# Attention heads of the second block: one output instruction per pair of heads, side transposes in two PSUM banks, an earlier weight split on GpSimd

### What is the reference?

```python
def second_block(x, ...):
    alpha = (2 * DEPTH_2) ** 0.25
    for l in range(DEPTH_2):                      # 2 layers
        x = _layer_norm(alpha * x + 0.5 * _swiglu(x, ...), ...)
        mix = _token_mixers(x, w_in[l], ..., w_out[l], l)
        x = _layer_norm(alpha * x + mix, ...)
        x = _layer_norm(alpha * x + 0.5 * _swiglu(x, ...), ...)
    return x

def _token_mixers(h, w_in, ...):
    a, b, c, d = jnp.split(h @ w_in, [...], axis=-1)
    o_a = _mixer_window(a, sink, slopes[:WIN_HEADS])        # 4 heads, bias and sink
    o_b = _mixer_mla(b, ...)                                # 4 heads, q and k from latents, rotary part
    o_c = _mixer_axial(c, ax_q_norm, ax_k_norm)             # 4 heads, no bias
    o_d = _mixer_diff(d, ...)                               # 4 heads of two halves:
    #   w = softmax(s0) - lam * softmax(s1); o = w @ v; o = rms_norm(o) * (1 - lam_init)
    return jnp.concatenate([o_a, o_b, o_c, o_d], axis=-1) @ w_out
```

### What was edited?

Values of both units of a pair now go to two halves of bank 4, and VectorE scales them in one instruction (for the halves of a differential head: one multiply into scratch and one addition). That frees bank 5, so the side jobs alternate between banks 5 and 7. In the loops of a pair both side jobs now stand ahead of the values, both `logits` stand ahead of the side jobs' copies, and the last pair's values stand ahead of the first output products. GpSimd no longer waits for the norm of the differential heads: it starts on the first weight chunk behind the latent transposes (`t_ps, tb + 15`) and computes the norm's inverse root in the middle of that chunk's split.

```diff
+        VALUES2, OTHER2 = 4, (5, 7)
+        CAT2 = (7, 5, 7, 5)
...
                     if u == 2:
+                        pe.wait_ge(t_out, tb + 7)
+                        pe.wait_ge(rope_ok, l * 2 + 1)
+                        group(3, 5)
+                    if u == 3:
                         pe.wait_ge(t_out, tb + 9)
...
                     if u == 4:
                         pe.wait_ge(d_land[s], landed)
+                        pe.wait_ge(t_out, tb + 10)
+                        queries(0, 5)
+                    if u == 5:
                         pe.wait_ge(t_out, tb + 11)
...
                     if u == 17:
                         pe.wait_ge(t_src, l * 2 + 4)
                         pe.wait_ge(t_out, tb + 16)
-                        pe_cat_T(pe, 1, 7)
+                        pe_cat_T(pe, 1, 5)
...
-                pool.wait_ge(var_ok, l * VAR2 + (VAR1 + 4))
-                inverse_root(pool, rsq[:, :, 0:4])
                 run = run2(l, 1)
-                pool.wait_ge(t_src, l * 2 + 4)
+
+                def diff_root(c0):
+                    if c0 == CH // 2:
+                        pool.wait_ge(var_ok, l * VAR2 + (VAR1 + 4))
+                        inverse_root(pool, rsq[:, :, 0:4])
+
                 pool.wait_ge(t_ps, tb + 15)
...
-                    dense_low(pool, run, c, 512)
+                    dense_low(pool, run, c, 512, diff_root if c == 0 else None)
...
-            def values(u):
-                pe.wait_ge(o_ok, n0 + u - 1)
-                pe_values(pe, u, n0 + u, units[u], pT_ring[u % 3], 0)
+            def values(a):
+                pe.wait_ge(o_ok, n0 + a)
+                for j in range(2):
+                    pe_values(pe, a + j, n0 + a + j, units[a + j], pT_ring[(a + j) % 3], 0,
+                              bank[VALUES2][:, j * P:(j + 1) * P])
...
                 if p:
                     between(a)
+                between(b)
+                if p:
                     values(a - 2)
-                    values(b - 2)
-                between(b)
                 if p + 2 < PAIRS2:
                     scores((a + 4, b + 4))
-            pe.wait_ge(pt_ok, n0 + UNITS2 - 1)
+            values(UNITS2 - 2)
             drain()
-            values(UNITS2 - 2)
-            values(UNITS2 - 1)
...
+            def output(a):
+                first = units[a]
+                factors = pair_of(rden4, a).unsqueeze(3).to_broadcast([P, 2, NT, 64])
+                src = bank[VALUES2][:, 0:2 * P].rearrange("p (u i d) -> p u i d", u=2, i=NT)
+                if first.half is None:
+                    dve.wait_ge(pv_ps, n0 + a + 2)
                     st.sync()
+                    dve.tensor_tensor(pair_out(a), src, factors, ALU.mult).then_inc(o_ok, 2)
+                    return
                 st.sync()
+                second = pair_of(rden4, a)[:, 1]
+                st.then(dve.tensor_scalar(second, second, nlam[:, 0:1], None, ALU.mult))
+                dve.wait_ge(pv_ps, n0 + a + 2)
+                st.sync()
+                st.link(dve.tensor_tensor(halves, src, factors, ALU.mult))
+                dve.tensor_tensor(first.out, halves[:, 0], halves[:, 1], ALU.add).then_inc(o_ok, 2)
...
                 inverse(a - 2)
-                inverse(b - 2)
                 if p + 1 < PAIRS2:
                     logits(a + 2)
+                    logits(b + 2)
                 between(a)
-                if p + 1 < PAIRS2:
-                    logits(b + 2)
+                between(b)
                 behind(a)
                 output(a - 2)
-                output(b - 2)
-                between(b)
                 behind(b)
```

More of the change, by code:

```diff
@@ L427, in build @@
         units2 = [units2[n] for n in order]
+        OUT_AT = [(n * 64 if n < 4 else 768 + (n - 4) // 2 * 64 if n < 12 else 512 + (n - 12) * 64 if n < 16
+                   else 256 + (n - 16) * 64) for n in order]
+        halves = tmp2[:, 1024:1280].rearrange("p (u i d) -> p u i d", u=2, i=NT)
         for us, banks in ((units1[:AH], [0, 1] * (AH // 2)),
@@ L1573, in pe_out @@
             pe.wait_ge(o_ok, last)
-            pe.wait_ge(t_out, tb + 18)
-            pe_cat_T(pe, 3, 7)
+            pe.wait_ge(t_out, tb + 17)
+            pe_cat_T(pe, 3, 5)
             for pos in (1, 2):
@@ L1661, in between @@
                         pe.wait_ge(d_land[s], landed)
+                        pe.wait_ge(t_out, tb + 10)
+                        queries(0, 5)
+                    if u == 5:
                         pe.wait_ge(t_out, tb + 11)
-                        queries(0, 7)
-                    if u == 5:
-                        pe.wait_ge(c_a, l * 2 + 1)
                         queries(1, 7)
                     if u == 6:
+                        pe.wait_ge(c_a, l * 2 + 1)
+                        keys_values(0, 5)
+                    if u == 7:
                         pe.wait_ge(c_a, l * 2 + 2)
-                        keys_values(0, 7)
-                    if u == 7:
-                        pe.wait_ge(kv_ok, l * 2 + 1)
                         keys_values(1, 7)
                     if u == 8:
+                        pe.wait_ge(kv_ok, l * 2 + 1)
+                        pe.wait_ge(rope_ok, l * 2 + 2)
+                    if u == 9:
                         pe.wait_ge(kv_ok, l * 2 + 2)
-                        pe.wait_ge(rope_ok, l * 2 + 2)
                     if 8 <= u < 12:
                         j = u - 8
-                        pe.wait_ge(t_out, tb + 11 + j)
+                        if j >= 2:
+                            pe.wait_ge(t_out, tb + 10 + j)
                         for b in range(2):
                             for i in range(NT):
-                                ins = pe.transpose(bank[7][0:BQ, b * S + i * P:b * S + (i + 1) * P],
+                                ins = pe.transpose(bank[OTHER2[j % 2]][0:BQ, b * S + i * P:b * S + (i + 1) * P],
                                                    (qm, km)[j % 2][:, i, 2 * (j // 2) + b], ident[:])
@@ L1690, in between @@
                         pe.wait_ge(t_out, tb + 16)
-                        pe_cat_T(pe, 1, 7)
+                        pe_cat_T(pe, 1, 5)
                     if u == 19:
                         pe.wait_ge(o_ok, l * UNITS2 + (UNITS1 + 16))
-                        pe.wait_ge(t_out, tb + 17)
+                        pe.wait_ge(t_out, tb + 16)
                         pe_cat_T(pe, 2, 7)
@@ L1736, in between @@
                         act.wait_ge(mla_ps, l * 3 + i + 1)
-                        act.activation(qm[:, i].rearrange("p h d -> p (h d)"), bank[7][:, 0:BH * BQ], ACT.Copy)\
+                        act.activation(qm[:, i].rearrange("p h d -> p (h d)"), bank[OTHER2[i]][:, 0:BH * BQ], ACT.Copy)\
                            .then_inc(c_a, 1)
@@ L1742, in head @@
                     act.wait_ge(t_ps, tb + 16 + pos)
-                    return act.activation(catTh[:, k], bank[7][:, h * S:(h + 1) * S], ACT.Copy, scale=colw2[:, k:k + 1])
+                    return act.activation(catTh[:, k], bank[CAT2[pos]][:, h * S:(h + 1) * S], ACT.Copy, scale=colw2[:, k:k + 1])
                 def behind(u):
@@ L1866, in between @@
                     if u == 2:
-                        group(3, 7)
+                        group(3, 5)
                     if u == 3:
@@ L1878, in between @@
                         dve.tensor_scalar(qkT2[0:BQ, at_b:at_b + 2, :],
-                                          bank[7][0:BQ].rearrange("p (b s) -> p b s", b=2),
+                                          bank[OTHER2[j % 2]][0:BQ].rearrange("p (b s) -> p b s", b=2),
                                           (BQ ** -0.5, 1.0)[j % 2], None, ALU.mult).then_inc(t_out, 1)
@@ L1909, in tail @@
                         k = 2 * OUT_ORDER[pos] + h
-                        ins = dve.scalar_tensor_tensor(low_tail[pos][:, h], bank[7][:, h * S:(h + 1) * S], colw2[:, k:k + 1],
+                        ins = dve.scalar_tensor_tensor(low_tail[pos][:, h], bank[CAT2[pos]][:, h * S:(h + 1) * S], colw2[:, k:k + 1],
                                                        catTh[:, k].bitcast(F32), ALU.mult, ALU.subtract)
                     ins.then_inc(t_out, 1)
-                dve_heads(dve, st, units2, l * UNITS2 + UNITS1, between, behind, evacs[2])
+                dve_heads(dve, st, units2, l * UNITS2 + UNITS1, between, behind, evacs[2], l * 2 + 1)
                 tail(2)
@@ L2373, in pe_probs_T, with pe_values @@
             ins.then_inc(pt_ps, 1)
-        def pe_values(pe, u, n, unit, pT, keep=1):
+        def pe_values(pe, u, n, unit, pT, keep=1, dst=None):
             pe_keep(pe, 4 + u % 2, keep)
             pe.wait_ge(pt_ok, n + 1)
+            dst = bank[4 + u % 2] if dst is None else dst
             rows = 32 if unit.dv <= 64 else P
@@ L2381, in pe_values @@
                     for r in range(0, P, rows):
-                        ins = pe.matmul(bank[4 + u % 2][r:r + rows, i * unit.dv:(i + 1) * unit.dv],
```

(34 more changed lines are left out.)

### What does the profiler show before the change?

How to read it: one execution, slowest core, us unless ns; L and a number is a source line. 1 busy time by engine, 2 the same in 40 slices (tenths; PEclk the granted TensorE clock), 3 DMA queues, 4 the chain that set the end, 5 groups by cost and what they waited for, 6 DMA issues and landing times.

```text
span 1721.3 us, 29605 instructions
## 1 busy us (share of the span) xinstructions
PE 1568.0 (91%) x11724; PEld 1195.1 (69%) x11733; DVE 937.6 (54%) x1543; ACT 618.8 (36%) x961; POOL 218.3 (13%) x241
## 2 busy tenths in 40 slices
PE   8989999767577667999999999999999999999998
PEld 6778985333233322688888778888788887788886
DVE  5575543111111110577786767777777776577667
ACT  5465441100010010443443743334433444653342
POOL 0232110000000000100015331000110115421000
PEclk9999999888888897999999999999999999999999
DMA  9524579999999999964545155533755445065501
GB/s 395 197 72 152 192 311 405 426 426 426 426 426 426 425 426 426 381 257 183 187 168 208 39 205 203 194 118 135 300 187 188 170 186 196 30 244 192 184 37 49
DMA packets 61110, 421.63 MB, mean 245 GB/s; under 512 B 7024, under 2 KB 16080, under 8 KB 17360
## 3 DMA queue, kind: packets, MB, share of 16 engines
q1 hardware_dynamic: 59280, 409.13, 60.3%
q10 hardware_dynamic: 1728, 11.03, 1.7%
HBM read 419.08 MB, written 1.05 MB: 244 GB/s over the span
## 4 chain that ended last, share of the span: by engine, by line
PE 68%; DMA 11%; SPq 7%; DVE 6%; issue 4%; POOL 2%; ACT 2%; DVEq 0%; ACTq 0%; POOLq 0%
PE bank L1174 17%; PE bank L1217 12%; DMA ring<-in_we 10%; PE bank L1176 9%; SPq L2065 7%; PE bank L2216 7%; PE bank L2145 5%; PE bank L2242 2%; PE bank L1557 2%; PE bank L695 2%; PE bank L1204 1%; PE bank L1195 1%; PE bank L669 1%; PE bank L1163 1%; PE bank L714 1%
## 5 line engine op out<-in xcount | busy, mean ns | idle before, releaser
L1174 PE MATMUL bank<-xhl,whu 128*128 128x512 f32 x1280 | 451.9, 396 | 0.0
L1176 PE MATMUL bank<-xhl,wlu 128*128 128x256 f32 x1280 | 357.5, 279 | 0.0
L1174 PEld LDWEIGHTS bank<-xhl,whu 128*128 128x128 f32 x1280 | 240.3, 188 | 58.0 <-DVE small L1347 0.2
L1176 PEld LDWEIGHTS bank<-xhl,wlu 128*128 128x128 f32 x1280 | 241.1, 188 | 3.3
L991 DVE TENSOR_TENSOR wlu<-ring,whu 128x2048 fp32r<-128x2048 f32 x84 | 192.5, 2292 | 43.9 <-ACT whu L986 43.9
L986 ACT ACTIVATE whu<-ring 128x2048 fp32r (+1 forms) x88 | 167.2, 1902 | 2.6 <-DMA ring<-in_wf 2.6
L991 DVE TENSOR_TENSOR wld<-ring,whd 128x1024 fp32r<-128x1024 f32 x80 | 99.0, 1238 | 113.4 <-ACT whd L986 113.4
L695 PE MATMUL bank<-ring,xg 128*32 128x256 f32 x1424 | 103.8, 430 | 40.2 <-DMA ring<-in_we 40.2
L986 ACT ACTIVATE whd<-ring 128x1024 fp32r (+1 forms) x80 | 84.8, 1060 | 128.5 <-PE bank L1217 128.5
L1284 ACT ACTIVATE sg<-sg 128x256 f32<-128x256 f32 x80 | 33.5, 418 | 266.1 <-DVE sg L1363 266.1
L2216 PE MATMUL bank<-ring_r,xTh 128*128 128x512 f32 x384 | 109.8, 397 | 4.6 <-DVE ring_r L524 2.4
(11 more groups left out here) (383 smaller groups left out, 2705.4 us busy)
## 6 DMA issues: line engine op xcount, KB each, us to landing
ring<-in_we SPq DMA_DIRECT2D x141, 1024.0 KB, 26.6
ring<-in_wf SPq DMA_DIRECT2D x88, 1536.0 KB, 6.6
ring<-in_w SPq DMA_DIRECT2D x52, 1024.0 KB, 5.0
more<-in_we SPq DMA_DIRECT2D x51, 1024.0 KB, 25.7
ring<-in_w SPq DMA_DIRECT2D x32, 256.0 KB, 3.6
ln<-in_ln ACTq DMA_DIRECT2D x6, 1024.0 KB, 5.4
bias<-in_bias ACTq DMA_DIRECT2D x2, 2048.0 KB, 9.9
bias<-in_bias SPq DMA_DIRECT2D x1, 2048.0 KB, 19.7
```

The lines of the kernel that those rows point to most:

```text
L1174: pe.matmul(into[:].rearrange("p (a s) -> p a s", a=2), whu[p][:, cols], xhl[:, :, k], start=(k == 0), stop=False, skip_group_check=True)
L1176: ins = pe.matmul(into[:, 0:S], wlu[p][:, cols], xh[:, k], start=False, stop=(k == KD - 1), skip_group_check=True)
```

### How fast was the old version?

| | |
|---|---|
| span of the profiled execution | 1721.3 us |
| its own time | 1723.06 us |
| PE busy | 1568.0 us, 91% |
| DVE busy | 937.6 us, 54% |
| ACT busy | 618.8 us, 36% |
| POOL busy | 218.3 us, 13% |
| chain that ended last | PE 68%, DMA 11%, SPq 7%, DVE 6%, issue 4%, POOL 2%, ACT 2% |

### What was predicted before the run?

TensorE was taken as the limit; 0.8 + 0.7 - 0.4 = 1.1 us per layer, with 0.3 us for logits 1.4 us, so 2.8 us for two layers: 1720.5 us predicted, range 1717.0 to 1724.0 us.

### What happened to the run time?

Run time stayed within half a per cent, up by 0.35%.

The changed kernel takes 1730.23 us (median of seven runs, 1728.23 to 1731.49) against 1723.96 us of the kernel before (1723.31 to 1724.84). The ratio is 1.0035, with a 95% interval of 1.0026 to 1.0045: slower by 6.3 us, outside the forecast range.

A forecast was written before the change was run, and what follows sets the result against it.

The forecast's parts named there:

- GpSimd's earlier start: Start of the output projection: GpSimd starting about 8 us earlier removes a 0.84 us wait, about 0.8 us gained per layer.
- The step that failed: Second output transpose (unit 17), now ahead of a pair's values, waits for the first's low tail: 0.4 us lost per layer.
- ScalarE limits the last pairs anyway: Last pairs of heads: ScalarE, busy 4.79 of 5 us, is the limit in any case; reason for only 0.4 us lost.
- Setting both transposes of a pair together: Pairs 1 to 5: one transposes-to-values turn of about 0.18 us goes in each, an estimated 0.7 us gained per layer.
- logits that no longer wait behind a transpose's copy: Heads: logits no longer waiting behind a side job's copy gain about 0.3 us per layer.
- The rival that was named: Single value bank stops TensorE 0.3 us each pair, unit 17 a full microsecond: about 1726 us; slower by over 0.2%: 0.10.

### Why was the prediction wrong?

**The main cause.** GpSimd's early weight split (casts to a high part, then subtractions for the low part) ran beside VectorE's scalings and products within SBUF and stopped them. The forecast had GpSimd's earlier start as a gain and put no price on it. With GpSimd put back as before and all the rest of the change kept, the kernel took 1722.94 us instead of 1730.23: GpSimd's part costs 7.3 us there. Put into the kernel before on its own it cost 3.15 us (1727.03 against 1723.88). A scaling of 128x2 numbers took 1.28 us instead of 0.22, one of 128x8 took 1.23 instead of 0.23, and two norm products took 1.91 instead of 0.88, each while GpSimd was subtracting. With the second half of the subtraction moved behind those products they were at 0.23 and 0.89 us, and the kernel at 1723.89. The kernel before had GpSimd wait for the scaled norm, and beside its subtraction VectorE then had only steps with an input in PSUM, or reciprocals: a low tail (the VectorE step that makes the low part of the transposed outputs from PSUM) took 0.88 us at 989.05 us, in the middle of it, and 0.87 us where GpSimd was idle.

The Trainium skill states this in "SBUF — State Buffer", section "Who interferes with whom": VectorE has one pair of SBUF ports of its own and shares a second with GpSimd; a `tensor_scalar` within SBUF may take the shared one for its two-port mode, a `tensor_tensor` with both inputs in SBUF reads through it, and whichever engine is first keeps it for its whole instruction. By the Trainium skill the other engine "fully blocks". The trace agrees: the held step of 1.28 us ended 0.02 us behind GpSimd's subtraction (978.81 and 978.79).

**The step that failed.** The forecast gave the second output transpose a loss of 0.4 us per layer, because it now stands ahead of a pair's values yet waits for the low tail of the first. It measured 2.77 us. That wait was foreseen, its size was not: the low tail's start was taken from the kernel before, 985.86, and it moved to 987.84, since the early split held up VectorE's steps ahead of it. The step that took GpSimd's earlier start as 0.8 us of gain and nothing else is what made this term so small. Without GpSimd's early split the same order waits 0.95 us, so even alone the term was more than twice as large as forecast. The reason given for 0.4 us, that ScalarE limits the last pairs anyway, did not hold either: in the changed kernel ScalarE itself waited for VectorE's maxima, 2.12 us at 982.08 and 1.65 us at 987.36. And GpSimd began 10.1 us earlier (973.92 against 984.05), not about 8, so that its casts and subtractions met the steps of the fifth and sixth pairs too.

**A second cost that the forecast did not have: the clock.** During the 2.77 us TensorE did nothing, and its clock fell. The windows of the changed kernel, first layer (the granted clock is the third number from the right):

```profile
986.00:987.00 1.00, 0.09 (x1) 0.00 (x0) 1.00 (x4) 0.00 (x0) 0.00 (x0) 1.00 0.00 0
987.00:988.00 1.00, 0.00 (x0) 0.00 (x0) 1.00 (x3) 0.64 (x3) 0.00 (x0) 1.00 0.00 0
988.00:989.00 1.00, 0.14 (x1) 0.17 (x2) 0.71 (x2) 1.00 (x4) 0.00 (x0) 0.50 0.00 0
989.00:990.00 1.00, 1.00 (x11) 0.67 (x15) 0.00 (x0) 0.79 (x4) 0.00 (x0) 0.50 0.00 0
990.00:991.00 1.00, 1.00 (x44) 1.00 (x48) 0.00 (x0) 0.00 (x0) 0.00 (x0) 0.50 0.00 0
991.00:992.00 1.00, 1.00 (x36) 0.91 (x29) 0.19 (x1) 0.92 (x3) 0.21 (x1) 0.80 0.00 0
```

TensorE begins again at 988.86, in the third of these windows. A granted clock of 0.50 is the lower of the two levels, 1.2 instead of 2.4 GHz. From the second output transpose to the last pair's first values took 4.21 us in the first layer (988.86 to 993.07) and 4.62 in the second (1498.76 to 1503.38), against 3.05 us with GpSimd as before (985.98 to 989.03): 1.16 and 1.57 us more. With one pair's order put back, so that the wait fell into pieces of 0.64 and 1.03 us with values between them, the clock stayed at 1.00, VectorE was as late as ever, and the kernel took 1726.04 us: 4.2 us less. The parts fit that: 1.10 us of waiting saved in each layer and 2.73 us of clock in both, less 0.40 us in each layer for a wait for ScalarE's copy, are 4.1 us. The two parts of the change also do not add up by themselves: GpSimd's alone cost 3.15 us and all the rest alone gained 0.94 (which the runs can't tell from nothing); that is 2.2 us lost, while together they lost 6.35 (1730.23 against 1723.88). The long wait, and the clock with it, needs both.

**The sum for the first layer.** The changed kernel against the one with GpSimd as before is 49.69 - 45.42 = 4.27 us between the marks (third unit's transposes to last output transpose). Of it 2.77 - 0.95 = 1.82 us are the longer wait, 1.16 us the clock, and 0.22 + 0.72 = 0.94 us two waits for scores, since ScalarE had its maxima late from VectorE. That leaves 0.35 us; a gap of 0.41 us among the last values, at 996.28, for which no cause is shown and which the second layer does not have, would cover it. In the second layer the same terms, with 1.57 us for the clock, come to 4.3 us against 49.45 - 45.23 = 4.22.

**What held.** Setting both transposes of a pair together, so that TensorE turns from transposes to values once and not twice, was forecast at 0.7 us per layer, and logits that no longer wait behind a transpose's copy at 0.3. At the seventh pair's transposes the changed kernel stood at 975.87 us against 976.68, having begun 0.08 us later, so 0.9 us were gained by then; how it splits between the two is not shown. The 0.84 us wait for GpSimd's low part, at the start of the output projection, did vanish, also with GpSimd as before, because the last pair's values now stand in front of the first products and fill it. But the rest of the new order gave most of it back: 0.95 us at the second output transpose, and 0.60 us ahead of the last values, which wait for the one value bank to be read. The forecast did not count the second. So without GpSimd's part the layer gains 0.65 and 0.85 us instead of 1.4, and the kernel is at 0.9995 of before (0.9986 to 1.0005), no difference that the runs can tell.

**The rival that was named.** The forecast's way to the slower side, 1726 us, was a stop of 0.3 us in every pair through the single value bank, and a full microsecond at the second output transpose. (With 0.3 us in all ten pairs its terms give 1727.8 us; 1726 is the sum for seven.) The pairs in the middle show no such stop (5.00 of 5 us busy from 970 to 975 us). The microsecond is close to the 0.95 us measured with GpSimd as before, but there the kernel was not slower. The direction came true by a cause that this rival did not hold.

### What carries over to other kernels?

Before work on GpSimd is moved, list what VectorE does in the stretch where it will land: a small scaling or product within SBUF there may wait for the rest of a GpSimd instruction, here 1.06 us for a scaling of two numbers per partition beside a subtraction of 1.25 us, and a wait that looks like lost time on an idle engine may be what keeps the two apart. A step set ahead of its cover should be priced by how late its input may come, not by where it lies today. And one wait of 2.77 us on TensorE cost another 1.16 and 1.57 us beyond its own length, because the clock fell with it; with waits of 0.64 and 1.03 us apart the clock stayed up.

### What did the runs show of the hardware that was not expected?

- A held step lost what was left of the GpSimd instruction, however little it did itself: beside subtractions of 1.25 us each, a step of 128x2 numbers lost 1.06 us, one of 128x8 lost 1.00 us, and two of 128x256 in a row lost 1.03 us together. With only GpSimd's part put into the kernel before, the 128x2 step began later within a subtraction, took 0.80 us and ended 0.05 us behind it (981.68 and 981.63).
- Casts on GpSimd held VectorE too, each for less: in the changed kernel a scaling of 128x2 numbers at 974.65 took 0.45 us instead of 0.22, among four casts that took 2.29 us together.
- Steps that read one input from PSUM kept their time beside GpSimd's subtraction: in the kernel before, the second low tail (an input in PSUM, one in SBUF) took 0.88 us from 989.05, inside a run of subtractions from 986.41 to 991.39, against 0.87 us in the changed kernel at 987.84, where GpSimd was idle. Reciprocals of 128x2 numbers within SBUF kept theirs as well: two took 0.22 us at 987.23, inside the same run.
- The clock fell at different points after the same wait of 2.77 us: at 988 us in the first layer, before TensorE began again at 988.86, and at 1500 us in the second (1.00 from 1499 to 1500, 0.50 from 1500 to 1503), more than 1 us after TensorE had begun again at 1498.76.
